# First mixer layer by seven half-block products in place of eight (Strassen) on normalised rows, with residual rows and half of its outputs kept in DRAM

## The chip, the cores and the metric

The kernel runs on one core of a Trainium2 chip. The metric is the device time of one execution in microseconds (us); lower is better. The engines of a core run their own queues and meet at semaphores: TensorE (PE), VectorE (DVE), ScalarE (ACT), GpSimd (POOL) and SyncE (SP), which here only issues DMAs. PE reads SBUF and writes PSUM (8 banks).

## What is computed

One encoder layer and a final norm, for a prompt of 512 tokens and a sample of 256 (768 token rows in all, D = 1024, hidden width 4096). All that the change touches is the end of it:

```python
h = h + (g_a * attn + g_c * conv) @ w_out[l]

u = _rms(h, norm_mlp[l])
h = h + jnp.square(jax.nn.relu(u @ w_mlp_in[l])) @ w_mlp_out[l]
return _rms(h, norm_final)[:, N_META:]
```

Every product is made to nearly float32 accuracy from three passes: each operand is split into a high part (a copy rounded to fp32r) and a low part (the operand less its high part), and PE adds high times high, high times low and low times high.

## The kernel before

**Units and queues.** The weights come as units of 128x1024, 512 KB each. SP loads them into four slots `raw`; ACT makes the high part (`whi`, L319, two slots), and in the stages shown here POOL makes the low part (`wlo`, L324) and PE multiplies (L359, or L1849 in the output projection, L1928 in the second mixer layer). `hi_ready`, `lo_ready` and `unit_used` count these three steps. There is no scheduler: each engine's queue is in the order in which its block of `build` is written, and a wait holds up all that stands behind it on its engine.

**Output projection** (L1849, eight units from `U_OUT`). `token_major` makes the 128-row tiles 0 to 5 of z @ w_out, first for columns 0 to 511, then for 512 to 1023. The last unit of a half runs tile by tile, six matmuls each, so that DVE (`h_add`, L1277) can add one tile after the other to the residual rows `h1`. Between the units of the second half PE transposes the left half of h (`h_transpose`, L1856); ACT and DVE split each transpose into `u2hi` and `u2lo` (L836, L1281) with the gain of the norm. The transposed rows are not divided by their root mean square.

**First mixer layer** (L359, 32 units from `U_IN`). Unit f makes 128 hidden features of all 768 rows: 8 blocks of 128 of the contraction, three passes, and 512 + 256 columns. The reciprocal root mean square comes later: ACT squares h (`h_square`, L831), takes one root (L872), and twelve matmuls by a diagonal (`spread_rms`, L1895) spread it over the partitions as `rbc`. DVE then makes max(psum, 0) * rbc (L1353) and ACT squares it in place (L913). All of `hid` (96 KB a partition) stays in SBUF, `h1` too.

**Second mixer layer** (L1928, 56 units from `U_FF`). It is already made by seven products of half blocks, on the halves of the hidden features, of the rows and of the output columns. Its sums of weights are made beside the first layer: ACT loads a piece of w_mlp_out into `wst` (`load_sums`, L841), DVE makes four sums (`weight_sums`, L1288 to L1294), ACT stores them to DRAM (`store_sums`, L846). DVE also makes the differences of the two row halves (`hid_diff`, L1339).

## Time and profile before

| | us |
|---|---|
| median of three runs (1272.1 to 1272.53) | 1272.23 |
| the profiled execution | 1272.31 |
| its span, first to last instruction | 1270.3 |
| output projection, last unit, to the end of the first layer | 757.8 to 1035.0 |
| of it the first layer | 764.6 to 1035.0 |
| second layer's matmuls | 1035.0 to 1247.2 |

PE is busy 98% of the span, DVE 64%, ACT 38%, POOL 20%. Start times below are us from the start of the span. A matmul's duration is longer than its pitch, since the next one starts before it ends; so the cost of a run of matmuls is read from the chain of work that ended last, which gives the time from the first to the last of a piece and their number.

### The profile page before, as it was taken

The page shows a single profiled execution, that of the slowest core. Times are in us where ns is not written, and L with a number is a line of the kernel's source. Part 1 is how long each engine was busy: PE and PEld are TensorE (multiplying, and loading weights), DVE is VectorE, ACT ScalarE, POOL GpSimd, SP SyncE. Part 2 cuts the span into 40 slices and gives each one's busy share as a digit, 9 for nine tenths or more (in the row PEclk, how much of TensorE's full clock was granted, in tenths as well). Part 3 has the DMA queues.
Part 4 walks back from the last instruction along what each step waited for, and adds up shares of the span by engine and source line. Part 5 has one row for each costly group of instructions (what it writes and reads, how often), then busy time and mean ns, then how long its engine had stood idle before and what let it go on. Part 6 is the DMA issues. An engine that isn't in the chain of part 4 may idle for free.

```text
span 1270.3 us, 17677 instructions
## 1 busy us (share of the span) xinstructions
PE 1247.0 (98%) x7037; PEld 1082.8 (85%) x7037; DVE 811.7 (64%) x966; ACT 486.4 (38%) x731; POOL 256.8 (20%) x172
## 2 busy tenths in 40 slices
PE   7999999999999999989999999999999999999997
PEld 5888888888889999978888888888888888888886
DVE  4799999998857777764833525364310146678865
ACT  6211123432256676753621233222212244454452
POOL 2000000000044344347222332323233310000001
PEclk9999999999999999999999999999999999999999
DMA  7222222333210011114353933767322134343342
GB/s 206 67 62 54 66 76 61 110 117 104 84 57 21 22 43 33 34 42 133 103 192 112 349 103 120 277 235 273 132 66 59 57 127 138 133 131 124 128 133 99
DMA packets 136693, 142.36 MB, mean 112 GB/s; under 512 B 10573, under 2 KB 106891, under 8 KB 134586
## 3 DMA queue, kind: packets, MB, share of 16 engines
q1 hardware_dynamic: 127488, 101.55, 26.7%
q10 hardware_dynamic: 9146, 40.01, 8.3%
q8 instruction: 39, 0.64, 0.2%
q14 instruction: 20, 0.16, 0.0%
HBM read 115.32 MB, written 26.21 MB: 111 GB/s over the span
## 4 chain that ended last, share of the span: by engine, by line
PE 92%; DVE 3%; issue 2%; ACT 2%; POOL 1%; ACTq 0%; POOLq 0%; DVEq 0%
PE psum L359 59%; PE psum L1928 17%; PE psum L1849 5%; PE psum L1713 4%; PE psum L1745 2%; PE psum L1584 1%; PE psum L1725 1%; PE psum L1671 1%; DVE acc L1029 1%; PE psum L1553 1%; DVE olo L1177 0%; PE psum L1856 0%; ACT whi L319 0%; PE psum L1731 0%; POOL wlo L324 0%
## 5 line engine op out<-in xcount | busy, mean ns | idle before, releaser
L324 POOL TENSOR_TENSOR wlo<-raw,whi 128x1024 fp32r<-128x1024 f32 (+2 forms) x70 | 166.4, 2377 | 665.6 <-ACT whi L319 665.6
L1029 DVE SCALAR_TENSOR_TENSOR acc<-cs,convw,acc 128x799 f32<-128x799 f32 x232 | 230.2, 1057 | 0.2
L319 ACT ACTIVATE whi<-raw 128x1024 fp32r<-128x1024 f32 (+1 forms) x113 | 114.0, 1009 | 289.4 <-PE psum L359 253.8
L359 PE MATMUL psum<-uhi,wlo 128*128 128x512 f32 x592 | 152.7, 339 | 0.0
L359 PE MATMUL psum<-uhi,whi 128*128 128x512 f32 x592 | 152.2, 338 | 0.5 <-DVE wlo L324 0.5
L359 PE MATMUL psum<-ulo,whi 128*128 128x512 f32 x592 | 152.4, 338 | 0.0
L1353 DVE SCALAR_TENSOR_TENSOR hid<-psum,rbc 128x768 f32<-128x768 f32 x32 | 30.6, 956 | 167.1 <-PE psum L359 167.1
L359 PE MATMUL psum<-u2hi,whi 128*128 128x512 f32 (+1 forms) x512 | 130.7, 336 | 0.0
L359 PE MATMUL psum<-u2hi,wlo 128*128 128x512 f32 (+1 forms) x512 | 130.3, 335 | 0.0
L359 PE MATMUL psum<-u2lo,whi 128*128 128x512 f32 (+1 forms) x512 | 130.3, 335 | 0.0
L913 ACT ACTIVATE hid<-hid 128x768 f32<-128x768 f32 x32 | 27.1, 847 | 200.6 <-DVE hid L1353 182.9
L359 PEld LDWEIGHTS psum<-uhi,whi 128*128 128x128 f32 x592 | 91.4, 188 | 14.0 <-issue 0.8
L359 PEld LDWEIGHTS psum<-uhi,wlo 128*128 128x128 f32 x592 | 91.6, 188 | 12.9
L359 PEld LDWEIGHTS psum<-ulo,whi 128*128 128x128 f32 x592 | 91.2, 188 | 12.4
L885 ACT ACTIVATE hidhi<-hid 128x768 fp32r<-128x768 f32 x56 | 47.3, 846 | 110.2 <-PE psum L1928 108.9
L359 PEld LDWEIGHTS psum<-u2hi,wlo 128*128 128x128 f32 x512 | 77.7, 188 | 11.2
L359 PEld LDWEIGHTS psum<-u2lo,whi 128*128 128x128 f32 x512 | 77.6, 188 | 11.2
L359 PEld LDWEIGHTS psum<-u2hi,whi 128*128 128x128 f32 x512 | 77.7, 188 | 10.9
L1327 DVE TENSOR_TENSOR hidlo<-hid,hidhi 128x768 fp32r<-128x768 f32 x56 | 53.6, 959 | 50.9 <-ACT hidhi L885 50.9
L1928 PE MATMUL psum<-whi,hidhi 128*128 128x512 f32 x168 | 65.4, 389 | 0.0
L1928 PE MATMUL psum<-whi,hidlo 128*128 128x512 f32 x168 | 65.4, 389 | 0.0
L1928 PE MATMUL psum<-fhi,hidhi 128*128 128x512 f32 x168 | 65.4, 389 | 0.0
(243 smaller groups left out, 2489.2 us busy)
## 6 DMA issues: line engine op xcount, KB each, us to landing
raw<-in_w_in SPq DMA_DIRECT2D x38, 512.0 KB, 4.0
wst<-in_w_mlp_out ACTq DMA_DIRECT2D x16, 1024.0 KB, 8.3
wsum<-wst ACTq DMA_DIRECT2D x16, 1024.0 KB, 5.2
raw<-in_w_mlp_in SPq DMA_DIRECT2D x32, 512.0 KB, 4.0
raw<-wsum SPq DMA_DIRECT2D x32, 512.0 KB, 4.1
raw<-in_w_mlp_out SPq DMA_DIRECT2D x24, 512.0 KB, 3.7
gates<-gout ACTq DMA_DIRECT2D x16, 384.0 KB, 2.4
gin<-gates SPq DMA_DIRECT2D x16, 384.0 KB, 3.1
```

Source lines behind the costliest of these rows:

```text
L319: nc.scalar.activation(whi[:, c % 2, 0:w], raw[:, c % 4, 0:w], ACT.Copy).then_inc(hi_ready, 1)
L324: eng.tensor_tensor(out=wlo[:, c % 2, 0:w], in0=raw[:, c % 4, 0:w], in1=whi[:, c % 2, 0:w].bitcast(F32), op=ALU.subtract).then_inc(lo_read ...
L359: mm = nc.tensor.matmul(out[:, o0:o0 + n], a, b[:, k, c0:c0 + n], start=first and step == 0, stop=last and step == 2)
L885: nc.scalar.activation(hidhi[u % 4][:, :, :], f_block(n, c), ACT.Copy).then_inc(hidhi_ready, 1)
L913: nc.scalar.activation(r, r, ACT.Square).then_inc(hid_ready, 1)
L1029: ins = nc.vector.scalar_tensor_tensor(out=a, in0=src, scalar=w, in1=a, op0=ALU.mult, op1=ALU.add)
L1327: nc.vector.tensor_tensor(out=hidlo[u % 4][:, :, :], in0=f_block(n, c), in1=hidhi[u % 4][:, :, :].bitcast(F32), op=ALU.subtract).then_inc( ...
L1353: nc.vector.scalar_tensor_tensor(out=hid[:, ds(i * 4 + c, 1), :], in0=psum[:, pair:pair + 1, 0:TQ], scalar=0.0, in1=rbc[:, :].rearrange("p ...
L1713: mm = nc.tensor.matmul(psum[:, q % 2, e * HALF:e * HALF + n], a[:, c0:c0 + P], b[:, grp["k0"] + k0:grp["k0"] + k0 + n], start=step == 0, ...
L1745: mm = nc.tensor.matmul(bank[:, 7, 0:2 * P], a[:, vt, hh * VD:(hh + 1) * VD], r[:, blk % 2, e, :], start=e == 0 and step == 0, stop=False)
L1849: mm = nc.tensor.matmul(out, a, b[:, kk, :], start=first and step == 0, stop=last and step == 2)
L1928: mm = nc.tensor.matmul(bank[:, P_BANKS[n % 2][tt]], a, b[:, kk, :], start=c == 0 and kk == 0 and step == 0, stop=c == PU - 1 and kk == 1 ...
```

## The change

The first layer is made by pairs. Pair s (of 16) holds two 128-feature columns of w_mlp_in, halved also in the contraction: four weight blocks 128x512 (in two `raw` slots). The activations are halved in contraction and rows (rows 0 to 383, 384 to 767). Seven products j = 0 to 6, each 4 blocks by 3 passes of one 384-column matmul, take the place of eight (16 units of two, 96 matmuls a pair, are now 84). The order is `IN_ORDER`: products 0 and 1 of pairs 0 and 1, the rest of pair 0, the rest of pair 1, then pair by pair.

- DVE makes four weight sums of 128x512 a pair (`in_sum`, `ws`). ACT makes the seven high parts (`in_hi`), POOL the seven low parts (`in_lo`), each of 512 columns, in four slots.
- Products 0, 2, 3 and 5 are copied out by ACT (`keep`); products 3, 4 and 6 go on adding in a bank that was copied, and wait for the copy. DVE adds psum and kept copy into the four quarters of the two hidden tiles (`combine_hidden`), and ACT applies Relu and then Square (`hid_square`), where there was one Square.
- The rows are divided by their root mean square before they are transposed: for each of the six row tiles a square, a root (`h_roots`), a reciprocal and a scaling (`h_scale`, rows 3 and 4 on POOL) into `hn`. `spread_rms`, `diag` and `rbc` are gone. The transposes of rows 0 to 383 stand before tile 5 of the output projection's last unit, those of the other rows before product 0 of pair 1; the 24 between the units are gone.
- The seven activation blocks `ub` are made once: ACT copies the transposes twice for products 0 and 1 (`first_raw`, `u2_hi`), the other half once (`second_raw`), and DVE, ACT and POOL make five sums and differences, their high and their low parts, 128x1536 each (`block_hi`, `block_lo`).
- `h1` (3 MB) is stored in DRAM by SP behind the fourth `raw` load; ACT waits for it (`h_stored`) before the first `keep`. The tiles of hidden features 2048 to 4095 (pairs 5 to 12) go from `stage` to DRAM by one DMA each on ACT's queue. SP loads them and `h1` back beside the second layer's units 4 to 22.
- The second layer's `weight_sums` are cut: two of a piece's four sums to a pair, in pairs 1 to 12, one before and one behind the pair's last two `in_sum`. `hid_diff` is made only for the tiles that stay in SBUF (pairs 0 to 4, 13 to 15).

```diff
+W_SLOT = (2, 0, 1, 3, 1, 3, 1, 3)
+PAIR_AT = (0, 1, 2, 3, 4, 8, 9, 10, 11, 12, 13, 14, 15, 5, 6, 7)
...
+            for i in range(5):
+                h_square(1, i), h_roots(i)
+            for k in range(KD):
+                if k < 4:
+                    first_raw(k)
+                u2_hi(k)
+            h_square(1, 5), h_roots(5)
+            in_hi(2), in_hi(3)
+            for k in range(KD):
+                second_raw(k)
+            in_hi(4), in_hi(5)
...
+            def in_pair(s):
+                last = s == NPAIR - 1
+                if s > 0:
+                    keep(s, 0)
+                    in_hi(7 * s + 4), in_hi(7 * s + 5)
+                    if s in (3, 5, 7, 9, 11, 13):
+                        store_sums((s + 1) // 2)
+                    keep(s, 2)
+                    in_hi(7 * s + 6)
+                    keep(s, 3)
+                    if not last:
+                        in_hi(7 * s + 7), in_hi(7 * s + 8)
+                    else:
+                        x_hi(0), f_hi(0)
+                hid_square(s, 0)
+                if s > 0:
+                    keep(s, 5)
+                    if not last:
+                        in_hi(7 * s + 9), in_hi(7 * s + 10)
+                    else:
+                        x_hi(1), f_hi(1)
+                hid_square(s, 1)
+                if s == 0:
+                    load_sums(2)
...
+            h_add(1, (0, 1))
+            for i in range(3):
+                h_recip(i), h_scale(i, hn_ready)
+                h_add(1, (i + 2,))
...
+            for s in range(NPAIR):
+                if s > 0:
+                    combine_hidden(s - 1, 1, 0), combine_hidden(s - 1, 1, 1)
+                combine_hidden(s, 0, 0)
+                if s + 1 < NPAIR:
+                    in_sum(s + 1, 2), in_sum(s + 1, 3)
+                combine_hidden(s, 0, 1)
+                pieces = ((s - 1) // 2 + 2, (0, 1) if s % 2 == 1 else (2, 3)) if 1 <= s <= 12 else None
+                if pieces:
+                    weight_sums(pieces[0], pieces[1][:1])
+                if s + 1 < NPAIR:
+                    in_sum(s + 1, 4), in_sum(s + 1, 6)
+                if pieces:
+                    weight_sums(pieces[0], pieces[1][1:])
+                if s > 0:
+                    hid_diff(s - 1, 0), hid_diff(s - 1, 1)
...
+                if s == 13 and e == 0 and m == 0:
+                    for half in range(2):
+                        dve.wait_ge(wst_stored[half], 32 * (PU // 2))
...
+            in_lo(0), in_lo(1)
+            h_scale(3), h_scale(4)
+            in_lo(2), in_lo(3)
+            gp.wait_ge(u2lo_ready, KD)
+            gp.wait_ge(unit_used, U_IN)
+            gp.tensor_tensor(out=r21[:, :, :], in0=ub[5][:, 0].bitcast(F32), in1=ub[5][:, 1].bitcast(F32), op=ALU.add).then_inc(r21_b22_made, 1)
+            in_lo(4), in_lo(5)
...
+                if j in (3, 4, 6):
+                    pe.wait_ge(kept_ready, 4 * s + {3: 1, 4: 2, 6: 3}[j])
```

The queue of DVE in the middle of the first layer, before. L1353 takes the product of a unit out of PSUM, L1339 is the difference of row halves, L1288 to L1294 the sums of one piece for the second layer:

```order
469 L1353 SCALAR_TENSOR_TENSOR hid<-psum,rbc 128x768
470 L1339 TENSOR_TENSOR hid<-hid 128x384
471 L1288 TENSOR_TENSOR wst_140<-wst_140 128x2x512
472 L1290 TENSOR_TENSOR wst_140<-wst_141,wst_140 128x2x512
473 L1292 TENSOR_TENSOR wst_141<-wst_141,wst_140 128x2x512
474 L1294 TENSOR_TENSOR wst_141<-wst_141 128x2x512
475 L1353 SCALAR_TENSOR_TENSOR hid<-psum,rbc 128x768
476 L1339 TENSOR_TENSOR hid<-hid 128x384
```

And the same queue in the changed kernel, from the combining of one pair's last products to that of the next (line numbers of the changed kernel; L1472 is `combine_hidden`, L1458 `in_sum`, L1489 `weight_sums`, L1557 `hid_diff`):

```order
507 L1472 TENSOR_TENSOR hid<-psum,kept 128x384 [waits kept_ready,unit_used] x3
508 L1458 TENSOR_TENSOR ws<-raw 128x512 [waits lo_ready,raw_landed1,raw_landed0]
509 L1458 TENSOR_TENSOR ws<-ws,raw 128x512 [waits lo_ready,s_made]
510 L1472 TENSOR_TENSOR hid<-psum,kept 128x384 [waits kept_ready,unit_used]
511 L1489 TENSOR_TENSOR wst_158<-wst_158 128x2x512 [waits wst_landed1]
512 L1458 TENSOR_TENSOR ws<-raw,ws 128x512 [waits lo_ready,s_made]
513 L1458 TENSOR_TENSOR ws<-raw 128x512 [waits lo_ready]
514 L1489 TENSOR_TENSOR wst_158<-wst_159,wst_158 128x2x512 [waits wst_made]
515 L1557 TENSOR_TENSOR hid<-hid 128x384 [waits hid_ready] x2
516 L1472 TENSOR_TENSOR hid<-psum,kept 128x384 [waits kept_ready,unit_used] x3
```

Where one instruction emptied a unit's bank, four combinings and four weight sums now stand in a row with the sums for the second layer, and the combining of a pair's last product stands behind all of them.

ACT's queue from the last products of a pair into the next, before (L841 and L846 are the loads and stores of `wst`, L913 the Square):

```order
445 L913 ACTIVATE hid<-hid 128x768 [waits relu_ready]
446 L319 ACTIVATE whi<-raw 128x1024 [waits unit_used,raw_landed0]
447 L913 ACTIVATE hid<-hid 128x768 [waits relu_ready]
448 L319 ACTIVATE whi<-raw 128x1024 [waits unit_used,raw_landed1]
449 L846 DMA wsum<-wst_142 128x2048 [waits wst_made]
450 L846 DMA wsum<-wst_143 128x2048
```

And in the changed kernel (L971 and L973 are Relu and Square, L966 `keep`, L958 `in_hi`):

```order
490 L971 ACTIVATE hid<-hid 128x768 [waits summed]
491 L973 ACTIVATE hid<-hid 128x768 [waits relu_ready]
492 L966 ACTIVATE kept<-psum 128x384 [waits summed,unit_used]
493 L958 ACTIVATE whi<-ws 128x512 [waits s_made,unit_used] x2
494 L971 ACTIVATE hid<-hid 128x768 [waits summed]
495 L973 ACTIVATE hid<-hid 128x768 [waits relu_ready]
496 L966 ACTIVATE kept<-psum 128x384 [waits summed,unit_used]
497 L958 ACTIVATE whi<-ws 128x512 [waits s_made,unit_used]
498 L958 ACTIVATE whi<-raw 128x512 [waits raw_landed3,unit_used]
```

The first `keep` of a pair (row 496), for which PE's fourth product waits, stands behind the Relu and the Square of the pair before (rows 494 and 495), which wait for all four combinings of DVE.

## Rows read from the trace of the kernel before

**Rows 1.** The chain that ended last, from 755 us: start, length, what, count.
```profile
769.06 0.66 PE psum L1856 x6
...
779.89 1.34 PE psum L1895 x12
781.23 253.76 PE psum L359 x1464
```
**Rows 2.** The same chain from 1030 us: the second layer's 128x512 matmuls.
```profile
1034.99 212.20 PE psum L1928 x936
```
**Rows 3.** Timeline, first layer: DVE's 1024-wide sums; start, duration, idle before in brackets.
```profile
788.02 1.23 DVE L1290 TENSOR_TENSOR wst<-wst,wst 128x1024 f32<-128x1024 f32 x1
789.28 3.31 DVE L1292 TENSOR_TENSOR wst<-wst,wst 128x1024 f32<-128x1024 f32 x1
```
**Rows 4.** Timeline of POOL at the same place, and one undisturbed (796.63).
```profile
788.29 3.21 POOL L324 TENSOR_TENSOR wlo<-raw,whi 128x1024 fp32r<-128x1024 f32 x1 [9.02 <-ACT whi L319]
796.63 2.40 POOL L324 TENSOR_TENSOR wlo<-raw,whi 128x1024 fp32r<-128x1024 f32 x1 [5.12 <-ACT whi L319]
```
**Rows 5.** Timeline 575 to 604: DVE with three subtractions, POOL with three operations.
```profile
577.33 5.53 DVE L1227 TENSOR_TENSOR cs<-cs,mu 128x768 f32<-128x768 f32 x3
...
577.65 2.88 POOL L324 TENSOR_TENSOR wlo<-raw,whi 128x1024 fp32r<-128x1024 f32 x1 [7.06 <-ACT whi L319]
580.52 1.53 POOL L1523 TENSOR_SCALAR lnacc<-lnsq 128x768 f32<-128x768 f32 x1
582.20 4.36 POOL L1526 TENSOR_TENSOR lnacc<-lnacc,lnsq 128x768 f32<-128x768 f32 x2
```
**Rows 6.** Timeline, the last unit of the projection: DVE's adds from PSUM, POOL beside.
```profile
757.84 0.69 DVE L1277 TENSOR_TENSOR h<-psum,h 128x512 f32<-128x512 f32 x1 [3.51 <-PE psum L1849]
759.20 0.69 DVE L1277 TENSOR_TENSOR h<-psum,h 128x512 f32<-128x512 f32 x1 [0.67 <-PE psum L1849]
...
757.67 2.41 POOL L324 TENSOR_TENSOR wlo<-raw,whi 128x1024 fp32r<-128x1024 f32 x1 [7.12 <-ACT whi L319]
```
**Rows 7.** Groups of DVE by form: busy us, mean ns, idle before.
```profile
L324 DVE TENSOR_TENSOR wlo<-raw,whi 128x512 fp32r<-128x512 f32 x1 | 0.7, 693 | 0.9 <-ACT whi L319 0.9
L1339 DVE TENSOR_TENSOR hid<-hid 128x384 f32<-128x384 f32 x16 | 8.8, 548 | 0.0
L953 DVE TENSOR_SCALAR xt<-xt,rstd 128x1024 f32<-128x1024 f32 x6 | 4.5, 754 | 0.2
```
**Rows 8.** Groups of POOL by form.
```profile
L324 POOL TENSOR_TENSOR wlo<-raw,whi 128x512 fp32r<-128x512 f32 x4 | 5.2, 1302 | 0.0
```
**Rows 9.** Groups of ACT by form.
```profile
L913 ACT ACTIVATE hid<-hid 128x768 f32<-128x768 f32 x32 | 27.1, 847 | 200.6 <-DVE hid L1353 182.9 <-issue 17.7
L319 ACT ACTIVATE whi<-raw 128x512 fp32r<-128x512 f32 x8 | 5.0, 628 | 6.6 <-PE psum L359 6.5
L836 ACT ACTIVATE u2hi<-psum,vec 128x768 fp32r<-128x768 f32 x8 | 7.2, 899 | 8.2 <-PE psum L1856 8.2
L831 ACT ACTIVATE junk<-h 128x512 f32<-128x512 f32 x12 | 7.6, 630 | 8.5 <-DVE h L1277 8.1
L872 ACT ACT_TABLE_LOAD x1 | 1.3, 1283 | 0.0
```
**Rows 10.** DMA issues: KB each and median us from issue to landing.
```profile
wst<-in_w_mlp_out ACTq DMA_DIRECT2D x16, 1024.0 KB, 8.3
wsum<-wst ACTq DMA_DIRECT2D x16, 1024.0 KB, 5.2
```
**Rows 11.** ACT's timeline: its queue while it issues two DMAs.
```profile
793.88 0.83 ACTq L846 DMA_DIRECT2D wsum<-wst  x2
```
**Rows 12.** PE's timeline after its longest wait after the start.
```profile
560.04 0.98 PE L359 MATMUL psum<-ohi,whi 128*128 128x512 f32 x2 [2.29 <-DVE olo L1177]
...
563.67 0.56 PE L359 MATMUL psum<-ohi,whi 128*128 128x512 f32 x2
```
**Rows 13.** Granted clock there: PE, PEld, DVE, ACT, POOL busy, then PEclk, DMA.
```profile
561.00:562.00 1.00, 1.00 (x5) 0.81 (x4) 1.00 (x2) 0.10 (x1) 0.00 (x0) 0.50 0.00 0
```

More of the change, by code:

```diff
@@ L862, in _ @@
             hi_unit(act, U_OUT, 0, 6)
[L863 to L872 removed]
+            hi_unit(act, U_OUT, 0, 7)
@@ new lines, in hid_square @@
+            def hid_square(s, e):
+                f = 2 * PAIR_AT[s] + e
+                act.wait_ge(summed, 4 * s + 2 * (e + 1))
+                nc.scalar.activation(hid_tile(s, e), hid_tile(s, e), ACT.Relu).then_inc(relu_ready, 1)
+                act.wait_ge(relu_ready, 2 * s + e + 1)
+                nc.scalar.activation(hid_tile(s, e), hid_tile(s, e), ACT.Square).then_inc(hid_ready, 1)
+                if f >= SPILLED:
+                    act.wait_ge(hid_ready, 2 * s + e + 1)
+                    act.dma_start(hid_away[:, f - SPILLED], stage[:, e]).then_inc(hid_stored[e], 16)
@@ new lines, in block_hi @@
+            def block_hi(j, src):
+                nc.scalar.activation(ub[IN_SLOT[j]][:, 0], src, ACT.Copy).then_inc(ub_hi, 1)
+            in_hi(0), in_hi(1)
+            for i in range(5):
[9 more added lines that the diff above has]
+            in_hi(4), in_hi(5)
@@ new lines, in _ @@
+            act.wait_ge(wst_stored[0], 32)
+            act.wait_ge(wst_stored[1], 32)
+            for k in range(4):
+                act.wait_ge(t_made, k + 1)
+                nc.scalar.activation(ub[IN_SLOT[2]][:, 0, k], r11[:, k], ACT.Copy).then_inc(ub_hi, 1)
+            act.wait_ge(r_made, 4 + KD)
+            block_hi(4, r22[:, :, :])
+            act.wait_ge(t_made, 5)
+            block_hi(3, rt2[:, :, :])
+            act.wait_ge(h_stored, 16)
+            keep(0, 0)
+            in_hi(6), in_hi(7)
@@ L874, in x_hi @@
+            act.wait_ge(t_made, 6)
+            block_hi(5, r21[:, :, :])
+            keep(0, 2)
+            in_hi(8)
+            act.wait_ge(t_made, 7)
+            block_hi(6, r12[:, :, :])
+            keep(0, 3)
+            in_hi(9), in_hi(10)
+            keep(0, 5)
             def x_hi(u):
@@ L916, in y_square @@
+            for s in range(NPAIR):
+                in_pair(s)
             def y_square(half, i, count):
@@ L930, in _ @@
                 n, c = u // PU, u % PU
+                if n == 3 and c == 0:
+                    for e in range(2):
+                        act.wait_ge(hid_stored[e], 16 * (KF - SPILLED) // 2)
                 if n == 3 and c < 3:
@@ L1270, in tile_made, with h_add @@
                     dve.wait_ge(unit_used, units)
-            def h_add(half):
-                for i in range(NT):
+            def h_add(half, tiles=range(NT)):
+                for i in tiles:
                     tile_made(out_tile, U_OUT + 4 * (half + 1), half, i)
@@ new lines, in _ @@
+            in_sum(0, 2), in_sum(0, 3), in_sum(0, 4), in_sum(0, 6)
+            h_add(1, (0, 1))
+            for i in range(3):
+                h_recip(i), h_scale(i, hn_ready)
+                h_add(1, (i + 2,))
+            h_recip(3)
+            u2_lo(0)
+            h_recip(4)
+            for k in range(1, 6):
+                u2_lo(k)
+            h_add(1, (5,))
+            u2_lo(6), u2_lo(7)
+            h_recip(5), h_scale(5, hn_ready)
+            for k in range(4):
+                dve.wait_ge(r_made, 4 + k + 1)
+                nc.vector.tensor_tensor(out=r11[:, k], in0=r12[:, k], in1=r11[:, k], op=ALU.subtract).then_inc(t_made, 1)
```

420 lines of the change are left out of this document (264 added, 156 removed).

## The prediction, as it was made before the changed kernel was run

> **What bounds the kernel now.** I read the chain of work that ended last first, from the end of the output projection on. It is PE without a break: 253.76 us for 1464 matmuls of the first layer, then 212.20 us for 936 of the second [rows 1, 2]. The first layer's alternate between 512 and 256 columns, 384 on average, 173.3 ns each; the second's have 512 and take 226.7 ns. A straight line through both (512 columns 226.7, 512 and 256 together 346.7) gives 13.3 ns and 0.417 ns a column, so a 384-column matmul should take 173.3 ns too. One product of the changed layer, 12 of them, is 2.08 us, a pair of seven products 14.56 us. PE waits for nothing here; DVE, ACT and POOL have room. The question is whether they still have it when each pair leaves them 14.56 us and gives them more.
>
> **What goes.** 1536 matmuls become 16 x 84 = 1344: 192 x 173.3 ns = **33.3 us** less. The twelve of the spread go, **1.3 us** [rows 1]. The 48 transposes stay, 0.66 us for six [rows 1], moved only. If nothing waited, the sum would be 1272.3 - 34.6 = 1237.7 us. The profiled execution (1272.31, span 1270.3) stands at the median, so the sum is made on 1272.3.
>
> **The port between DVE and POOL.** In the timelines DVE's sum at 788.02 runs its 1.23 us while POOL's operation, begun at 788.29, takes 3.21 us in place of 2.40; DVE's next, at 789.28, takes 3.31 and ends 1.09 us after POOL's [rows 3, 4]. At 577.33 the two alternate: three subtractions of DVE take 5.53 us, with POOL's first operation between the first two and its second between the last two [rows 5]. Adds of a PSUM and an SBUF operand run at 0.69 us beside POOL's undisturbed 2.41 [rows 6]. So DVE with two operands in SBUF and POOL exclude each other, one operation at a time in turn. No row shows this for widths of 384 and 512. The page "SBUF — State Buffer" of the Trainium skill ("Who interferes with whom") says that a DVE instruction with two SBUF inputs and a GpSimd instruction that reads SBUF block each other for the whole instruction, whatever their size; the trace agrees for 768 and 1024.
>
> An operation that has waited holds the port some 0.12 us less than its duration (3.21 - 0.96 = 2.25 for 2.40; 1.09 for 1.23). So I take 1.2 us for POOL's low part of 512 columns (1.30) [rows 8], 0.6 for an `in_sum` (0.69), 1.1 for a `weight_sums`, 0.45 for a `hid_diff` (0.55) [rows 3, 7]. A pair from 2 to 5 then needs of this port 7 x 1.2 + 4 x 0.6 + 2 x 1.1 + 2 x 0.45 = **13.9 us**; the full durations would make 15.4. Before, 16.6 us held two units of POOL (4.8) and at most 6 us of DVE.
>
> **One pair.** Count from X, where the first `keep` of a pair is done and PE may start product 3. DVE combines (0.5), then both engines take turns: two `in_sum` and the low parts of products 4 to 6 until 5.5; products 3 and 4 end at 4.6, the combine behind them at 5.3; then sum, low part, `in_sum`, low part, `in_sum`, low part, sum, low part, two `hid_diff`, until 14.7. Only now does DVE reach the combining of product 6, whose matmuls ended at 8.8: 1.0 us for two; then on ACT Relu and Square, 1.75, since the Square waits for the Relu (0.85 each) [rows 9], and the `keep`, 0.5. The next X comes at **18.0 us** where PE has 14.56 of work. The chain closes on itself (combine, square, keep, product 3, product 4, combine), so waiting doesn't wear off; the port stands idle for the last 3.9 us. Four pairs: 4 x 3.44 = **13.8 us**.
>
> Pairs 6 to 12 have no `hid_diff` (0.9 less) and so don't wait for the last low part (1.2 less), but ACT waits for its Square and issues a store behind it (two issues take 0.83; 0.45 more) [rows 11]: 16.35 us, 7 x 1.79 = **12.5 us**. Pair 13 has neither, but DVE's first combine waits for the last stores of the sums, issued behind `in_hi` at 1.9 us and 5.2 in flight [rows 10]: 16.2 us; pair 14 some 14.7. Together **1.8 us**.
>
> **The start.** Zero is DVE's add of tile 0, 757.84 [rows 6] (2.6 us earlier after the change, since 24 transposes went); the next tiles follow at 1.36 us.
> - Row by row: add 0.7, square with its read 0.75, table load 1.28, root 0.3, reciprocal and scaling 0.9 [rows 6, 7, 9]. The table load was hidden before. DVE must scale a row before it adds the next but one, so row 2 is scaled at 7.3; PE is ready at 5.3. The sixth transpose then waits until ACT has squared rows 3 and 4 and made two copies (10.8), the eighth for 12.8; a copy of 384 columns from PSUM costs 0.5 (0.90 for 768). Tile 5 ends at 14.6, products 0 and 1 at 18.7, **5.3 us** late.
> - The blocks: POOL's sum of 1536 columns takes 3.4 us at its rate, DVE's 1.7, ACT's copies 1.35. DVE's first difference (19.8) waits for a low part, its second (24.1) for POOL's first block sum, the third and fourth for low parts, its second low part (33.4) for POOL's second block operation. Product 2 of pair 0 runs from 30 to 37.7 in pieces, product 3 can start at 38.9, product 4 at 42.6, product 6 at 49.95, and ends at 52.0. Unstalled it would end at 30.4: **21.6 us** late, the 5.3 included.
> - Pairs 0 to 2: ACT squares both tiles of pair 0 before the first `keep` of pair 1: product 3 of pair 1 at 58.9. It then issues the load of the next piece at 57.4 to 58.3, which takes 8.3 us [rows 10]; DVE waits for it behind that pair's combine, and with it all that follows. Product 3 of pair 2 starts at 76.9; unstalled 47.1. So the start costs **29.8 us**.
> - The store of `h1` is issued at 15.7 and wanted at 31.2; three times the 5.2 us of 1 MB are 15.6 [rows 10]. Nothing, or 1 us.
>
> **The end.** The first units of the second layer stand behind pair 15's last squares: 0.5 us. The loads back (9 MB in 75 us beside 128 GB/s of weights) have some 12 us of lead each: nothing, at worst 4 us if one comes late. The spill stores are 6 MB in 115 us on a queue without other haste: nothing.
>
> **Sum.** -33.3 - 1.3 + 29.8 + 13.8 + 12.5 + 1.8 + 0.5 = +23.8: **1296 us**. With the full durations at the port a pair costs 1.3 more and the start some 3: 11 x 1.3 + 3 = 17, 1313. Lower bound of the waits: none in the pairs, 17.5 in the start (below).
>
> **Rivals.**
> 1. *The port isn't held for these short operations.* Then a pair's chain from the combine of product 4 is 4.9 us of DVE, 1.0, 1.75 and 0.5, and ends before product 3 of the next is due. The start keeps its dependences without turns: product 6 of pair 0 ends 12 us late, pair 2 is 17.5 late by squares and the load. -34.6 + 17.5 + 1.5 = -15.6: **1257 us, faster**. For it: no row of such width; two short operations may pass each other. Against: rows 3 to 5 show the block at two widths, with no exception. 0.15.
> 2. *Only the start waits.* If in the pairs POOL's low parts fall while DVE waits anyway, no more than one before the last combine, PE keeps 14.56: 1272.3 - 34.6 + 29.8 + 2.3 = **1270 us**. Against: two to four low parts become due in that stretch. 0.15, between 1262 and 1280.
> 3. *The clock falls too.* After a wait of 2.29 us PE's granted clock was 0.50 of full, the level of 1.2 GHz, and twelve matmuls took 3.63 us for 2.08: 1.55 us [rows 12, 13]. Here every pair has a wait of 3.4 or 1.8. In the longer pairs slow products 3 and 4 end while the port is busy anyway, so I take nothing; if every fall counts, 14 x 1.55 = 22: **1318 us**. 0.1. The page "TensorE: Matmul & The Clock Gate" ("HAM oscillation — how this bites in real kernels") says that a kernel whose waits recur at every tile falls back after each; by it this rival would be the likeliest.
>
> **How the numbers follow.** Forecast (1283 to 1308) 0.6, rivals 0.15, 0.15, 0.1. Within 0.2% (2.5 us, what a measurement tells from no change) lies a third of rival 2. So faster 0.25, same 0.05, slower 0.7. The range from 1257 to 1313 takes in rivals 1 and 2 in part, and the full durations.
>
> **What would show it.** Right: `whi`-to-`wlo` operations of POOL at 512 columns with means over 1.6 us, `in_sum` over 1 us; product 3 of pairs 2 to 12 waiting for a `keep` after 3 us without matmuls; pairs of 18 and 16.4 us; 24 transposes in two groups; waits of 30 us before pair 2. Wrong: means at 1.30 and 0.69 us and PE without gaps (rival 1), a PEclk under 9 in the first layer (rival 3), or 384-column matmuls at another pitch than 173 ns, which would move the sum by 1.3 us a nanosecond.

## The result, and the profile after

The changed kernel takes **1294.74 us** (median of 5 runs, 1293.22 to 1296.47) against 1272.23 us before (median of 5, 1270.83 to 1272.53): ratio **1.0183**, 95% interval 1.0169 to 1.0196. It is slower by 22.5 us, though PE has 204 matmuls less to do. The profiled execution has a span of 1292.8 us.

The head of the page of the changed kernel: busy time, share of the span and instructions of each engine; then PE's busy tenths and the granted clock in 40 slices of 32.3 us.

```profile
span 1292.8 us, 17939 instructions
...
PE 1229.9 (95%) x6833; PEld 1089.7 (84%) x6833; DVE 931.2 (72%) x1079; ACT 583.4 (45%) x932; POOL 362.5 (28%) x255
...
PE   7999999999999999989999987888988999999997
...
PEclk9999999999999999999999997999999999999999
```

Seven of the eight slices from 743 to 1002 us, the start and the first mixer layer, have a digit of 7 or 8 for PE, where the kernel before had a chain of PE without a break [rows 1]. What PE waited for between 755 and 1035 us, from the view of waits (total, times, longest):

```profile
PE psum L2156 <- ACT kept L966: 25.3, 12, 3.9
PE psum L2156 <- DVE ub L1517: 6.3, 4, 3.6
PE psum L2156 <- DVE ub L1477: 3.1, 2, 2.7
PE psum L2102 <- DVE ub L1435: 2.2, 3, 1.4
```

Two main kinds of waits: 12 for a copy of ACT (`keep`), one in nearly every pair; and some for the activation blocks `ub` and the transposes, all in the start. The waits for `keep` are the front of product 3 of a pair. PE's timeline: start, duration, and in brackets the idle time before it and what ended it (pairs 1 to 6, then pair 13 and the first matmul of the second layer).

```profile
811.61 0.58 PE L2156 MATMUL psum<-ub,whi 128*128 128x384 f32 x2 [2.80 <-ACT kept L966]
829.38 0.59 PE L2156 MATMUL psum<-ub,whi 128*128 128x384 f32 x2 [1.38 <-ACT kept L966]
846.70 0.65 PE L2156 MATMUL psum<-ub,whi 128*128 128x384 f32 x2 [2.24 <-ACT kept L966]
864.48 0.58 PE L2156 MATMUL psum<-ub,whi 128*128 128x384 f32 x2 [1.39 <-ACT kept L966]
881.81 0.58 PE L2156 MATMUL psum<-ub,whi 128*128 128x384 f32 x2 [2.26 <-ACT kept L966]
900.77 0.58 PE L2156 MATMUL psum<-ub,whi 128*128 128x384 f32 x2 [3.87 <-ACT kept L966]
...
1018.44 0.58 PE L2156 MATMUL psum<-ub,whi 128*128 128x384 f32 x2 [1.86 <-ACT kept L966]
...
1056.93 0.39 PE L2177 MATMUL psum<-whi,hidhi 128*128 128x512 f32 x1
```

From one product 3 to the next it is 17.77, 17.32, 17.78, 17.33 and 18.96 us, where PE has 14.56 us of matmuls; from pair 6 to pair 13, seven periods take 117.67, 16.8 each. Pairs 1 to 12 lose 32.1 us in all (206.83 from 811.61 to 1018.44, for 12 x 14.56); 22.5 of it stand in these brackets, some 5 in matmuls at the lower clock (the clock's part below), the rest in the first matmul behind each wait and in small gaps.

Why the copy is late shows in one period, 864.48 to 881.81. DVE, then POOL, then the end of it on ACT:

```profile
869.18 0.56 DVE L1472 TENSOR_TENSOR hid<-psum,kept 128x384 f32<-128x384 f32 x1 [1.89 <-PE psum L2156]
869.66 2.37 DVE L1489 TENSOR_TENSOR wst<-wst,wst 128x1024 f32<-128x1024 f32 x1
871.95 1.78 DVE L1458 TENSOR_TENSOR ws<-raw,ws 128x512 f32<-128x512 f32 x1
873.65 1.78 DVE L1458 TENSOR_TENSOR ws<-raw 128x512 f32<-128x512 f32 x1
875.36 2.31 DVE L1489 TENSOR_TENSOR wst<-wst 128x1024 f32<-128x1024 f32 x1
877.59 1.01 DVE L1557 TENSOR_TENSOR hid<-hid 128x384 f32<-128x384 f32 x2
878.53 1.01 DVE L1472 TENSOR_TENSOR hid<-psum,kept 128x384 f32<-128x384 f32 x2
...
869.65 3.52 POOL L1762 TENSOR_TENSOR wlo<-raw,whi 128x512 fp32r<-128x512 f32 x2
873.14 3.44 POOL L1762 TENSOR_TENSOR wlo<-ws,whi 128x512 fp32r<-128x512 f32 x2
...
879.57 0.84 ACT L971 ACTIVATE hid<-hid 128x768 f32<-128x768 f32 x1 [5.60 <-DVE hid L1472]
880.45 0.84 ACT L973 ACTIVATE hid<-hid 128x768 f32<-128x768 f32 x1
...
881.20 0.47 ACT L966 ACTIVATE kept<-psum 128x384 f32<-128x384 f32 x1
```

POOL works without a gap from 869.65 to 876.58 and each of its four operations takes 1.74 us; DVE's four, with two operands in SBUF, take 1.78 to 2.37 each in the same stretch. Then DVE alone needs 1.0 us for two combinations, the last at 879.5, ACT makes Relu and Square until 881.3, and then at once the copy that PE waits for at 881.81. The start, PE and DVE:

```profile
783.33 0.98 PE L2156 MATMUL psum<-ub,whi 128*128 128x384 f32 x2 [3.56 <-DVE ub L1517]
...
802.87 0.98 PE L2156 MATMUL psum<-ub,whi 128*128 128x384 f32 x2 [2.70 <-DVE ub L1477]
...
754.13 0.69 DVE L1431 TENSOR_TENSOR h<-psum,h 128x512 f32<-128x512 f32 x1 [12.06 <-PE psum L2087]
...
773.40 7.45 DVE L1511 TENSOR_TENSOR r<-r,r 128x384 f32<-128x384 f32 x4 [2.37 <-ACT r L923]
...
782.62 7.37 DVE L1517 TENSOR_TENSOR ub<-r,ub 128x384 fp32r<-128x384 f32 x4
```

Groups by form, for rows 7 and 8 of before: busy us, mean ns, idle before.

```profile
L1762 POOL TENSOR_TENSOR wlo<-ws,whi 128x512 fp32r<-128x512 f32 x64 | 103.6, 1627 | 93.1 <-ACT whi L958 93.0
L1489 DVE TENSOR_TENSOR wst<-wst,wst 128x1024 f32<-128x1024 f32 x16 | 33.9, 2116 | 0.1
L1458 DVE TENSOR_TENSOR ws<-raw,ws 128x512 f32<-128x512 f32 x16 | 25.7, 1605 | 0.0
```

POOL's low part of 512 columns has gone from 1302 ns [rows 8] to 1627, and a 512-wide subtraction of DVE from 693 ns [rows 7] to 1605 for half of the `in_sum` (1024 for the others). The 1024-wide `weight_sums` took 1.23 us undisturbed [rows 3] and take 2.12 here, but they met POOL before the change too, one in four of them above all:

```profile
L1292 DVE TENSOR_TENSOR wst<-wst,wst 128x1024 f32<-128x1024 f32 x8 | 24.4, 3046 | 0.3
```

Over all 32 the mean has gone from 1.74 us (55.6 us in all) to 2.02 (64.6). What is new is above all the `in_sum`.

### The profile page after: what moved, and what is told of

Read it like the earlier page. It is cut to its first block and busy times, and to the rows that moved or that the text cites. A ratio compares the mean times of both kernels' runs of the same rounds, so it can differ in the third digit from the quotient of the medians.

```text
span 1292.8 us, 17939 instructions
## 1 busy us (share of the span) xinstructions
PE 1229.9 (95%) x6833; PEld 1089.7 (84%) x6833; DVE 931.2 (72%) x1079; ACT 583.4 (45%) x932; POOL 362.5 (28%) x255
## 5 line engine op out<-in xcount | busy, mean ns | idle before, releaser
L2156 PE MATMUL psum<-ub,whi 128*128 128x384 f32 x896 | 237.7, 347 | 35.7 <-ACT kept L966 25.3
L352 POOL TENSOR_TENSOR wlo<-raw,whi 128x1024 fp32r<-128x1024 f32 (+2 forms) x37 | 82.8, 2239 | 465.3 <-ACT whi L347 465.3
L347 ACT ACTIVATE whi<-raw 128x1024 fp32r<-128x1024 f32 (+1 forms) x80 | 79.5, 994 | 288.3 <-PE psum L415 252.7
L2156 PEld LDWEIGHTS psum<-ub,whi 128*128 128x128 f32 x896 | 166.4, 195 | 44.9 <-issue 36.6
L2156 PE MATMUL psum<-ub,wlo 128*128 128x384 f32 x448 | 154.1, 344 | 0.0
L1762 POOL TENSOR_TENSOR wlo<-ws,whi 128x512 fp32r<-128x512 f32 x64 | 103.6, 1627 | 93.1 <-ACT whi L958 93.0
L2156 PEld LDWEIGHTS psum<-ub,wlo 128*128 128x128 f32 x448 | 87.0, 194 | 0.0
L1762 POOL TENSOR_TENSOR wlo<-raw,whi 128x512 fp32r<-128x512 f32 x48 | 79.6, 1670 | 11.2 <-ACT whi L958 11.2
L352 DVE TENSOR_TENSOR wlo<-raw,whi 128x1024 fp32r<-128x1024 f32 (+1 forms) x39 | 47.1, 1208 | 26.1 <-ACT whi L347 26.1
L2177 PE MATMUL psum<-wlo,hidhi 128*128 128x512 f32 x168 | 65.4, 389 | 0.0
```

What stands on the lines that cost most here:

```text
L347: nc.scalar.activation(whi[:, c % 2, 0:w], raw[:, c % 4, 0:w], ACT.Copy).then_inc(hi_ready, 1)
L352: eng.tensor_tensor(out=wlo[:, c % 2, 0:w], in0=raw[:, c % 4, 0:w], in1=whi[:, c % 2, 0:w].bitcast(F32), op=ALU.subtract).then_inc(lo_read ...
L1762: gp.tensor_tensor(out=wl, in0=in_source(s, j), in1=wh.bitcast(F32), op=ALU.subtract).then_inc(lo_ready, 1)
L2156: mm = nc.tensor.matmul(bank[:, IN_BANK[s % 2][j], 0:TH], a[:, k], b[:, k], start=j in (0, 1, 2, 5) and k == 0 and step == 0, stop=k == 3 ...
L2177: mm = nc.tensor.matmul(bank[:, P_BANKS[n % 2][tt]], a, b[:, kk, :], start=c == 0 and kk == 0 and step == 0, stop=c == PU - 1 and kk == 1 ...
```

## The experiments

The theory was the prediction's: in the pairs DVE and POOL take turns at a shared port, DVE reaches the last combination late, and the chain combination, square, copy, product 3 closes on itself; the start is late by DVE's and POOL's block operations. The kernel before was run beside each group of runs; its median there is 1272.04 for the first four experiments, 1271.1 for the next three, 1271.29 for e8 and e9, 1272.03 for e10; so times of different groups compare to about 1 us. What stands ahead of the layer's start also differs by up to 2.2 us from one profiled execution to another (753.3 in e3 to 755.6 in e1). Where the text says "from zero", it counts from DVE's add of tile 0: 754.13 in the changed kernel, 755.55 in e1, 754.83 in e2, 753.93 in e5, 755.34 in e6, 754.62 in e7, 754.01 in e8, 753.74 in e9, 754.72 in e10. A product is 12 matmuls, and all 1344 of the layer are in the traces, so the start of each product is counted off in PE's timeline.

### 1. One engine's order at a time

**e1_act_order**: on ACT the first copy of the next pair, and two high parts, go ahead of the second hidden square.

```diff
 in_pair(s), s > 0:
-    keep(s, 0)
-    in_hi(7 * s + 4), in_hi(7 * s + 5)
 ...
+    if not last:
+        keep(s + 1, 0)
+        in_hi(7 * s + 11), in_hi(7 * s + 12)
     hid_square(s, 1)
```

> One change to the changed kernel, on ACT's queue: the keep of product 0 and the high parts of products 4 and 5 of the next pair stand ahead of the Relu and Square of the second tile, not behind them. Theory (the chain combine, Relu, Square, keep, product 3 closes on itself): product 3 no longer waits; the Square is wanted only for the keep ahead of product 4, 2.1 us later, so pairs 2 to 12 go from 17.4 us on average to 15.3 to 16 and the time falls by about 20 us, to 1272 to 1278. Rival (the port between DVE and POOL is full, and the order behind it is of no account): pairs stay over 17 us and the time over 1290.

Measured: **1277.63 us** (ratio to before 1.0043, 1.0026 to 1.0060), 17.1 less than the changed kernel and in the theory's range. From product 3 of pair 2 to that of pair 13 a period takes 15.7 us on the mean (825.57 to 997.78), for 17.2 (829.38 to 1018.44). The copy no longer stands behind 1.75 us of Relu and Square, and PE is busy for 205.14 of the 215 us from 815 to 1030, in place of 192.47.

**e2_dve_order**: on DVE the second weight sum of a pair and the `hid_diff` go behind the pair's last combination; ACT's store of the sums moves behind the copy of product 3, since the sums are ready later (in the changed kernel its two issues left no gap ahead of the next copy: 984.11 and 984.47, copy at 985.34).

```diff
 combine_hidden(s - 1, 1, 0), combine_hidden(s - 1, 1, 1)
+if 2 <= s <= 13:
+    weight_sums((s - 2) // 2 + 2, (1,) if s % 2 == 0 else (3,))
+if s > 1:
+    hid_diff(s - 2, 0), hid_diff(s - 2, 1)
 ...
-if pieces:
-    weight_sums(pieces[0], pieces[1][1:])
-if s > 0:
-    hid_diff(s - 1, 0), hid_diff(s - 1, 1)
```

> One change to the changed kernel, on DVE's queue: the second weight sum of a pair and its two hid_diff stand behind the combining of the pair's last product, not ahead of it (the stores of the sums move behind the keep of product 3, but for the last). Same work. Theory (the position of DVE's work ahead of the last combine costs, not its amount): 2.3 to 3.4 us leave the chain, pairs come down to 14.6 to 15 us, the time falls by 25 to 29 us, to 1266 to 1270. Rival (the amount of work at the port costs, 13.9 us a pair): the waits only move, pairs over 16.5 us, time over 1285.

Measured: **1266.48 us** (0.9954, 0.9937 to 0.9971): 28.3 us less than the changed kernel and faster than the kernel before. The window of 815 to 1030 of the changed kernel: start and end, length, then busy us of PE, PEld, DVE, ACT and POOL with their instructions, then PE's granted clock as a share of full.

```profile
815.00:1030.00 215.00, 192.47 (x1062) 186.84 (x1062) 144.37 (x133) 111.68 (x187) 144.56 (x88) 0.98 0.60 204
```

The same stretch of e2, in two windows:

```profile
815.00:900.00 85.00, 84.69 (x485) 84.12 (x484) 66.09 (x68) 51.14 (x84) 66.85 (x41) 0.99 0.68 224
900.00:1030.00 130.00, 128.62 (x735) 126.83 (x734) 84.08 (x85) 80.45 (x133) 93.92 (x59) 1.00 0.64 210
```

PE is busy for 213.31 us in place of 192.47, and a period from pair 2 to pair 13 takes 14.9 us on the mean (828.51 to 992.46), as the theory had it (14.6 to 15). Nothing was taken away in e2: the same operations share the same port. So the port's work of a pair, 13.9 us by the prediction's sum, does fit beside 14.56 us of matmuls; what cost some 2.3 us a pair was that three operations of DVE which nobody waited for stood ahead of the one that closed the chain.

### 2. The port's two sides

**e3_no_sums** leaves part of the computation out: `weight_sums` of pieces 2 to 7 on one column of 512, `hid_diff` on two of 384. **e4_pool_short** leaves part out too: POOL's low parts on 2 of 512 columns from pair 2 on. In e3 DVE's share of the port goes down, in e4 POOL's; the orders are the changed kernel's.

```diff
+if j > 1:
+    out, x, y = out[:, :, 0:1], x[:, :, 0:1], y[:, :, 0:1]
 nc.vector.tensor_tensor(out=out, in0=x, in1=y, op=ALU.subtract)
...
-gp.tensor_tensor(out=wl, in0=in_source(s, j), in1=wh.bitcast(F32), op=ALU.subtract)
+n = HALF if q < 14 else 2
+gp.tensor_tensor(out=wl[:, 0:n], in0=in_source(s, j)[:, 0:n], in1=wh[:, 0:n].bitcast(F32), op=ALU.subtract)
```

> The changed kernel with its order untouched, but weight_sums of pieces 2 to 7 work on one column in place of 512 and hid_diff on two in place of 384; so the second layer's sums are left out, and the output is another. Theory: without their 2.2 + 0.9 us of port time and the turns of POOL that come with them, no pair waits for a keep; pairs at 14.6 us, the start unchanged (28 us late before pair 2), time about 1264. Rival (ACT's queue of keeps, high parts and squares is too long by itself): waits for keep remain, 1 us or more in each pair.

> The changed kernel, but from pair 2 on POOL makes its low parts of 2 columns in place of 512, so most of the low part of the weights is left out and the output is another. DVE's and ACT's work and all order stay. Theory of the port (DVE is late because it takes turns with POOL): in_sum falls to 0.69 us and weight_sums to 1.23 from pair 2 on, DVE's 4.9 us fit behind product 4, pairs at 14.6 us, time about 1264. Rival (DVE's own queue is too long whatever POOL does): DVE's durations fall but pairs stay above 16 us and the time above 1280.

Measured: **1262.12** and **1264.04 us** (one run each, beside 1272.04), for the 1264 that the theory gave both. DVE's groups by form in e4, 830 to 1030 us:

```profile
L1458 DVE TENSOR_TENSOR ws<-raw 128x512 f32<-128x512 f32 x25 | 17.1, 683 | 0.0
L1489 DVE TENSOR_TENSOR wst<-wst,wst 128x1024 f32<-128x1024 f32 x11 | 13.4, 1215 | 0.0
L1458 DVE TENSOR_TENSOR ws<-raw,ws 128x512 f32<-128x512 f32 x13 | 8.9, 683 | 0.0
```

With POOL's operations short, the same instructions of DVE take 683 ns in place of 1605 and 1215 in place of 2116. PE is then busy for 215.00 of the 215 us from 815 to 1030 in both kernels, whichever side is taken away. e4 is the one that shows the port: it takes no work from DVE, and DVE is on time. e3 takes away the operations that e2 moved and the pair's other weight sum, so it says much the same as e2. In both it is DVE's way to the last combination that gets shorter; ACT's copies and the DMAs, untouched in both, were late only behind it. That the sum of the two engines' work is not the limit here, e2 shows, which leaves the sum as it was.

### 3. Both orders

**e5_both_orders** is e1 and e2 together.

> Edit: both orders of e1_act_order and e2_dve_order together, nothing left out. Theory (the kept rows of product 3 are late on ScalarE and the weight sums late on VectorE, each able to hold the pair alone): with both out of the way no product of pairs 2 to 13 waits for kept rows or for hn, the steady pairs go at the pure 14.56 us, the first layer's start stays 28 us late, and the time falls from e2's 1266.5 by the 5.0 us of waits for kept rows that e2 still had and perhaps little more: 1262 to 1265. Rival (one order alone already lets the pairs go at the port's own limit, since VectorE and GpSimd take turns whatever the order): no gain over e2, 1266 to 1268, with the waits moved to wlo, the weights' low part made by GpSimd.

Measured: **1266.46 us** (0.9958, 0.9942 to 0.9973), the same as e2. The rival's number, but not its reason: PE is busy for 84.73 of 85 us from 815 to 900, so the port does not hold the pairs. The pairs gain what the theory said. From zero, product 3 of pair 2 starts at 70.85 us in place of e2's 73.68, and product 3 of pair 13 at 232.59 in place of 237.62, 5.0 us earlier. All but 0.2 of it is lost in one period: from product 3 of pair 13 to that of pair 14 it is 19.37 us, in e2 14.56. DVE and PE of e5 there:

```profile
995.74 0.56 DVE L1475 TENSOR_TENSOR hid<-psum,kept 128x384 f32<-128x384 f32 x1 [13.10 <-DMA wsum<-wst]
...
1002.14 0.90 PE L2160 MATMUL psum<-ub,whi 128*128 128x384 f32 x2 [2.50 <-POOL wlo L1766]
```

DVE stands still for 13.10 us, waiting for the store of the seventh piece of sums, and goes on 9.2 us behind pair 13's product 3 (986.52). In e2 the same wait takes 9.06 us and ends 5.2 us behind it (997.66 for 992.46), without a wait of PE. In e5 the store is issued later against the pairs, 0.8 us behind product 3 in place of 1.9 us ahead of it: the copy that lets product 3 start now goes ahead of the last Relu and Square, and the store still stands behind them. PE waits 2.50 us for a low part, and its granted clock is 0.55 from 1002 to 1005. e10 below takes this wait out.

### 4. The start

**e6_start_dve**: POOL's two 1536-wide operations of the start go to DVE, ahead of the four differences and of `block_lo(3)`.

```diff
 h_recip(5), h_scale(5, hn_ready)
+nc.vector.tensor_tensor(out=r21[:, :, :], in0=ub[5][:, 0].bitcast(F32), in1=ub[5][:, 1].bitcast(F32), op=ALU.add)
 ...
+nc.vector.tensor_tensor(out=ub[IN_SLOT[4]][:, 1], in0=r22[:, :, :], in1=ub[IN_SLOT[4]][:, 0].bitcast(F32), op=ALU.subtract)
 block_lo(3, rt2[:, :, :])
```

> Edit: of the changed kernel, only the start is altered: the two large GpSimd block operations there (r21 and the low part of b22, which read 7.4 us on VectorE's side while both alternate) are made by VectorE instead. Theory (the start is late because VectorE's and GpSimd's large block operations slow each other turn by turn): the low part of the third block ends about 7 us earlier, product 2 of pair 0 with it, plus up to 3 us from a clock that is at half for less long: 1286 to 1289. Rival (the start is a chain of block operations that is as long on VectorE alone, since exclusive turns only share the same port time): 1293 to 1297, no gain.

Measured: **1291.17 us** (1.0151, 1.0134 to 1.0168), 3.6 less than the changed kernel and between the two. The gain is in the trace too: from zero, product 3 of pair 1 starts at 55.3 us in place of 57.5. **e9_short_sums** leaves out part of the computation: DVE's own block sums on 2 of each 384 columns.

```diff
-nc.vector.tensor_tensor(out=r11[:, k], in0=r12[:, k], in1=r11[:, k], op=ALU.subtract)
+nc.vector.tensor_tensor(out=r11[:, k, 0:2], in0=r12[:, k, 0:2], in1=r11[:, k, 0:2], op=ALU.subtract)
 ... and so for r21 and for the last sum, r12
```

> Edit: of the changed kernel, VectorE's block sums of the start are made on 2 of each 384 columns (four of r11, r21 and r12: 7.45, 1.74 and 2.85 us of VectorE); part of the computation is left out, the high and low parts stay whole. Theory (the start is bound by the chain of VectorE's block operations): about 3.5 us less before product 2 of pair 0 (the first copies of ScalarE are ready 3 us before the sums) and 4 us less behind it: 7 to 8 us in all, 1286 to 1289. Rival (the start is bound by the transposes, by ScalarE's copies or by TensorE at half clock): 1292 to 1295, and the waits of TensorE pass to ScalarE's lines.

Measured: **1291.0 us** (1.0155, 1.0133 to 1.0177), 3.7 us less than the changed kernel, where 7 to 8 was expected and 12 us of DVE's durations were touched; just below the rival's range too. DVE's timeline of e9, and POOL's first operation there:

```profile
774.59 3.58 DVE L1511 TENSOR_TENSOR r<-r,r 128x2 f32<-128x2 f32 x4 [2.47 <-ACT r L923]
...
774.46 3.48 POOL L1772 TENSOR_TENSOR r<-ub 128x1536 f32<-128x1536 f32 x1
...
779.95 8.46 DVE L1517 TENSOR_TENSOR ub<-r,ub 128x384 fp32r<-128x384 f32 x4
...
797.25 1.76 DVE L1477 TENSOR_TENSOR ub<-r,ub 128x1536 fp32r<-128x1536 f32 x1 [1.55 <-ACT ub L979]
```

A difference of 2 columns still takes 0.9 us beside POOL's operation. The three sums shrink by 7.1 us in all, not by 12 (7.45 to 3.58, 1.74 to 0.15, 2.85 to 1.24), and two low parts take 2.2 us longer (7.37 to 8.46, 1.74 to 2.82), since POOL's next operations now fall beside them; and twice DVE still waits 1.55 us for ACT's high part. From zero, product 3 of pair 1 comes 3.3 us earlier (54.2 for 57.5), nearly as much as the whole time fell. So in the start too DVE's time depends on what POOL does beside it, and on an order in which DVE waits for ACT while it has other work; which share each has no run separated. A term of DVE there can't be taken at its duration in the trace.

**e7_all** is e5 and e6, with two `in_sum` of pair 1 earlier in the start and the table for the root loaded ahead.

> Edit: both orders of e5, the start of e6, and in the start the two input sums of pair 1 moved ahead of VectorE's last block operation and the load of the Sqrt table moved ahead of the first activation. Theory (start and pairs are separate terms and add): e5's 1262 to 1265 less the 5 to 8 us that e6 gains, 1254 to 1260. Rival (the pairs' order sets the time by itself and the start's gain is given back as a wait in pair 1 or 2): as e5, 1262 to 1266.

Measured: **1261.93 us** (0.9920, 0.9903 to 0.9936), 4.5 less than e5: the start's gain adds to that of the pairs (from zero, product 3 of pair 1 starts at 51.0, e5's at 55.4). It is above the theory's range, since e5 itself, on which that was built, came out 1.5 to 4.5 us higher, and the gain is just under the 5 to 8 expected.

### 5. Two versions to the end

**e8_best** makes the last block sum before `block_lo(5)`, and moves the store of the sixth piece of sums on ACT.

```diff
 r21 = rt2 - r21
-block_lo(5, r21[:, :, :])
 r12 = r22 - r12
+block_lo(5, r21[:, :, :])
 block_lo(6, r12[:, :, :])
```

> Edit: to e7_all two moves. In the start, VectorE makes the last block sum (r12) before the low part of block 5 instead of behind it, so that ScalarE's two high parts no longer leave it idle for 1.55 us each (rows of e7: block operations from 793.35 to 801.1). In pair 11 ScalarE starts the store of the sixth weight sums one product earlier: in e7 VectorE stood idle for 13.1 us before the first combination of pair 12, waiting for that store to free the buffer, and GpSimd's low part came 2.5 us late for TensorE. Theory: the wait for wlo at pair 12 goes (2.5) and the last low part of the start ends some 4 us earlier, of which the 1.9 us that TensorE waits there is to be had: 1257 to 1259. Rival (both waits are only the front of longer ones, the combination and the kept rows being next): 1260.5 to 1262.

Measured: **1257.14 us** (0.9886, 0.9869 to 0.9902), 4.8 less, the theory's number for half of its reason. The wait of 1.91 us in the start is gone, and from zero product 3 of pair 6 comes 2.7 us earlier (121.6 for 124.3), more than the 1.9 expected. Another 1.3 us is luck: the period from pair 13 to pair 14 takes 17.88 us for e7's 19.15, with the same wait ahead of it, because PE's granted clock stayed at 1.00 behind it (0.55 in e7). The other half failed: the wait for `wlo` is still there, since the expectation named the wrong store. The view of waits of e8, 965 to 1000 us, and PE's row:

```profile
DVE hid L1478 <- DMA wsum<-wst: 13.2, 1, 13.2
...
994.73 0.62 PE L2164 MATMUL psum<-ub,whi 128*128 128x384 f32 x2 [2.58 <-POOL wlo L1776]
```

**e10_best2** issues the seventh store, the right one, behind the first `keep` of pair 13 at 975.7 in place of 979.8, puts the sixth back where e7 had it, and in the start puts `block_lo(3)` ahead of the low part of block 4 and the two `in_sum` behind all blocks.

```diff
     keep(s + 1, 0)
+    if s == 12:
+        store_sums(7)
     in_hi(7 * s + 11), in_hi(7 * s + 12)
```

> Edit: to e8_best two moves. (1) The wait of e8 for wlo (2.58 us at 994.73) stands behind 13.2 us in which VectorE's combination waited for the store of the seventh weight sums, issued at 979.81 by ScalarE; the move of e8 touched the sixth and was the wrong one. Here ScalarE issues the seventh right behind the kept rows at 975.1, some 4 us earlier. (2) In the start VectorE makes the low part of block 3 directly behind those of block 2, before that of block 4, and two input sums of pair 1 behind all blocks: TensorE waited 5.86 us there at 789.67. Theory: the wlo wait goes (2.5 us); the wait of 5.9 us goes, of which about 2 us stay as a gain because block 6 ends the chain (some 794.4 in place of 797.2): 1252 to 1254.5. Rival (the start's end is set by VectorE's sum of work, so that an order gains nothing; the store is bound by its landing and not by its issue): 1256.5 to 1258.

Measured: **1254.38 us** (1251.94 to 1254.98; 0.9855, 0.9839 to 0.9872), at the upper end of the theory's range, with one of its two terms. PE's longest wait:

```profile
792.71 0.98 PE L2162 MATMUL psum<-ub,whi 128*128 128x384 f32 x2 [5.00 <-ACT kept L966]
```

The wait for `wlo` is gone: from pair 13 to pair 14 it is 14.56 us in place of 17.88, and the time falls by 2.8. In the start the wait of 5.86 us for block 3 became one of 5.00 us for a copy, one product on: from zero, product 3 of pair 0 comes 5.0 us earlier (30.7 for 35.7), product 4 1.7, product 3 of pair 6 0.3 (121.3 for 121.6). So there the rival was right and the reordering gained next to nothing. What holds the rest of the start no run separated.

## Why the prediction was right

The forecast was 1296 us, the time is 1294.74. Its steps, with what the trace has for each. Zero is DVE's add of tile 0, in the changed kernel at 754.13; the predicted times are the prediction's. The first line is uncertain by 1 us: zero lies between 753.3 and 755.6 in the experiments.

| step | predicted, us | in the trace |
|---|---|---|
| zero earlier than before's 757.84 | 2.6 | 3.7 |
| zero to product 3 of pair 1 | 58.9 | 57.5 |
| zero to product 3 of pair 2 | 76.9 | 75.25 |
| four periods, pairs 2 to 5 | 4 x 18.0 = 72.0 | 71.4 |
| seven periods, pairs 6 to 12 | 7 x 16.35 = 114.5 | 117.7 |
| from there to the second layer | 16.2 + 14.7 + 4 x 2.08 = 39.2 | 38.5 |
| zero to the second layer | 302.6 | 302.8 |

Before, the last line is 277.0 us (757.84 to 1034.8). So the layer and its start cost 25.8 us more, zero came 3.7 earlier and the rest of the kernel takes 0.4 longer (0.5 forecast): 22.5 us, the difference of the two spans. That the time came out within 1.3 us is in part luck: pairs 6 to 12 cost 3.2 us more than forecast, and 4.1 us less elsewhere in the table (1.65 up to pair 2, 1.1 ahead of zero, 0.7 at the end, 0.6 in pairs 2 to 5) made up for it.

- **Matmuls.** 173.3 ns for 384 columns holds: seven products in 14.56 us is the period wherever nothing waits, as from pair 14 to pair 15 (product 3 at 1034.05 and 1048.61). The chain that ended last in e3 has a stretch of 1200 matmuls, 174 ns each:

```profile
811.48 208.91 PE psum L2158 x1200
```

- **The port.** Right in kind and size at widths no row of before had. POOL's 512-wide operations have means of 1.63 and 1.67 us (over 1.6 was named), DVE's `in_sum` 1.02 to 1.61 (over 1 was named); e4 shows the same instructions at 683 ns. Rival 1 (no exclusion for short operations, 1257) is out by these means.
- **The chain.** The link that closes it is the one named: last combination 879.5, Relu and Square to 881.3, copy, product 3 at 881.81; e1 and e2 take out one link each. DVE's last operation with both operands in SBUF ends at 878.6, 3.2 us before product 3; the prediction's own times give 3.3 (14.7 to 18.0), its "3.9" is a slip that nothing was built on. Rival 2 (only the start waits, 1270) is out for this order; e2, 1266.5, is what it looks like.
- **Pairs 6 to 12** are the step that was mis-sized: 0.46 us a period too short, 3.2 in all. Product 3 starts at 900.77, 916.98, 932.61, 949.58, 967.57, 984.55, 1001.49 and 1018.44. The plain periods among the seven take 16.94 to 16.98 us, 0.4 less than those from pair 2 and pair 4 (17.33). Forecast were 2.1 us less for the port and 0.45 more for ACT's store. ACT's term holds: the copy starts 0.48 us behind the Square. So the port gave some 0.9 us, the two `hid_diff` alone. The other 1.2, for POOL's last low part, was not there to gain: in the period above it had ended at 876.58, before `hid_diff` began (877.59). A third term was left out: in pairs 5, 7 and 9 ACT also issues the load of `wst` behind that store, and the copy starts 1.50 us behind the Square:

```profile
966.94 0.49 ACT L966 ACTIVATE kept<-psum 128x384 f32<-128x384 f32 x1 [1.50 <-issue]
...
983.91 0.49 ACT L966 ACTIVATE kept<-psum 128x384 f32<-128x384 f32 x1 [0.48 <-ACT stage L973]
```

  The period from pair 9 to 10 is 17.99 us for it, and the one from pair 5 to 6, with the load and `hid_diff`, 18.96. Up to pair 4 the load's issue runs beside the Square and costs the copy 0.2 us. The periods from pair 6 and from pair 7 (16.21 and 15.63) are shorter than the plain ones; there some of DVE's sums missed POOL's operations (1.22 us at 907.25), and why no run shows.
- **The start** was 1.65 us too long at pair 2, and the waits there are those forecast: from zero, product 3 of pair 0 starts at 37.7 for 38.9, product 4 at 41.7 for 42.6, product 6 at 48.7 for 49.95. One link in it was wrong: the load of `wst` issued at 809.97 had landed before DVE wanted it (its 1024-wide sum starts without a wait), and the period from pair 1 to pair 2 is 17.8 anyway, as from pair 3 to pair 4.
- **The clock.** Windows behind the waits for `keep` of pairs 3 and 4, and one of the start, in the changed kernel (PE's busy time and matmuls stand first, the granted clock third from the end):

```profile
847.00:850.00 3.00, 3.00 (x11) 3.00 (x10) 2.47 (x3) 1.49 (x4) 2.84 (x2) 0.52 1.03 423
865.00:868.00 3.00, 3.00 (x18) 2.68 (x17) 2.26 (x2) 2.28 (x5) 3.00 (x2) 1.00 1.01 410
784.00:793.00 9.00, 5.80 (x15) 3.80 (x15) 9.00 (x5) 1.64 (x4) 5.58 (x3) 0.50 0.00 0
```

  Behind 3 of the 12 waits (pairs 1, 3 and 6: 2.80, 2.24 and 3.87 us) PE ran at 0.50 of its clock, the level of 1.2 GHz, for some 3.5 us: in pair 3 11 matmuls in 3 us in place of 18, and some 1.6 us lost each time, the 1.55 of the prediction. Behind the other nine, waits of 2.26 and 2.92 us among them, it stayed at 1.00. Rival 3 thus took 5 us of PE's time, not 22, and less of the kernel's: the periods of pairs 1 and 3 are 0.45 us longer than those of pairs 2 and 4 (17.77 for 17.33), of which 0.2 are the load's issue, and that of pair 6 is shorter than the next plain ones. As the prediction argued, the slow products end while DVE is still at its sums. What the lower clock cost in the start was not separated; the forecast had nothing for it. The page "TensorE: Matmul & The Clock Gate" of the Trainium skill ("HAM oscillation — how this bites in real kernels") describes a kernel in which the clock falls behind every one of its recurring waits, which are longer than most of these; in this trace it does so behind a quarter of them, and of two waits of nearly one length (2.24 and 2.26 us) behind one and not behind the other.
- **Rows in DRAM, spill, loads back.** Predicted at nothing, or 1 us; the second layer to the end takes 235.9 us for 235.5 before, and the 3 MB of `h1` land in 9.4 us for the 15.6 taken. That was read from the traces; no run took the transfers out. Their issues on ACT's queue did cost, in pairs 5 to 12 (above).

What the prediction did not see is how cheap the cure was. It had 13.9 us of port work for 14.56 of matmuls in hand, and put the cost of a pair at 3.4 us without asking what another order of DVE's queue would cost. With other orders, two operations of the start moved from POOL to DVE and the root's table loaded earlier, the changed kernel is faster than the one before (e10, by 1.45%); what was slow in the pairs was the order they were written in.

## What to carry to other kernels

When two engines share a port, sum the port's work first: if it fits beside the bound engine, a loss is a matter of order, and what must move is the work nobody waits for, to behind the operation that closes the chain from one iteration to the next. An operation's duration on a shared port is not what it costs: cutting sums that took 12 us down to 2 columns shortened them by 7.1 and the kernel by 3.7 (e9). A wait can be removed and the next one behind it take its place (the reordering of e10). And a total that hasn't moved doesn't say that nothing was gained: e5 gained 5.0 us in the pairs and lost 4.8 in one period at the end, which only the times of each pair show.
